# Linear attention in a ten-stage fp32 network: the low weights of the eight output gate chunks move from VectorE to GpSimd

**Profiler page.** The page is one execution under the profiler, slowest core; times in us unless marked ns, Lnnn a source line. Parts: engine busy times, 40 slices in busy tenths (PEclk is TensorE's granted clock), DMA queues, the critical chain, the costliest instruction groups (busy, mean ns, idle before and its releaser), DMA issues. The chain is left out here.

```text
span 1887.4 us, 28705 instructions
## 1 busy us (share of the span) xinstructions
PE 1850.1 (98%) x10480; PEld 1588.4 (84%) x10480; DVE 1300.5 (69%) x1861; ACT 1035.8 (55%) x1577; POOL 124.0 (7%) x119
## 2 busy tenths in 40 slices
PE   8999999999999999999999999999999999999998
PEld 7888778888888888788889887888888889989886
DVE  5775696777577657867765865777765657766864
ACT  5554686655456545865544454666465543435553
POOL 1000000000000001200000000104310112100000
PEclk9999999999999999999999999999999999999999
DMA  6665444566576665246655565544135654346553
GB/s 195 192 191 189 139 152 145 183 184 196 189 246 193 201 189 167 90 139 191 199 194 178 174 196 172 171 141 119 56 113 170 186 169 140 115 135 190 178 179 123
DMA packets 215660, 314.78 MB, mean 167 GB/s; under 512 B 16658, under 2 KB 115192, under 8 KB 215552
## 3 DMA queue, kind: packets, MB, share of 16 engines
q1 hardware_dynamic: 212704, 306.76, 51.8%
q0 software_dynamic: 2784, 6.52, 1.1%
q10 hardware_dynamic: 64, 0.02, 0.0%
HBM read 312.18 MB, written 3.16 MB: 167 GB/s over the span
## 5 line engine op out<-in xcount | busy, mean ns | idle before, releaser
L2421 DVE TENSOR_TENSOR w_lo<-w_raw,w_hi 128x1024 fp32r<-128x1024 f32 (+1 forms) x565 | 675.8, 1219 | 317.9 <-ACT w_hi L1654 315.9
L1654 ACT ACTIVATE w_hi<-w_raw 128x1024 fp32r<-128x1024 f32 (+1 forms) x589 | 606.9, 1045 | 410.6 <-PE acc L872 266.2
L867 PE MATMUL acc<-w_hi,norm_both 128*128 128x512 f32 (+1 forms) x1280 | 321.8, 394 | 1.0 <-DVE norm_both L2440 1.0
L867 PEld LDWEIGHTS acc<-w_hi,norm_both 128*128 128x128 f32 x1280 | 234.0, 188 | 49.8 <-issue 1.7
L867 PE MATMUL acc<-w_hi,inner_hi 128*128 128x512 f32 (+1 forms) x880 | 271.0, 389 | 1.5 <-DVE inner_lo L2440 1.5
L867 PE MATMUL acc<-w_hi,inner_lo 128*128 128x512 f32 (+1 forms) x880 | 266.6, 384 | 0.0
L872 PE MATMUL acc<-w_lo,inner_hi 128*128 128x512 f32 (+1 forms) x880 | 230.3, 383 | 0.0
L987 PE MATMUL acc<-norm_both,w_hi 128*128 128x512 f32 x704 | 223.5, 399 | 2.7 <-issue 2.3
L867 PEld LDWEIGHTS acc<-w_hi,inner_lo 128*128 128x128 f32 x880 | 164.6, 188 | 31.1
L872 PEld LDWEIGHTS acc<-w_lo,inner_hi 128*128 128x128 f32 x880 | 164.2, 188 | 30.9
L867 PEld LDWEIGHTS acc<-w_hi,inner_hi 128*128 128x128 f32 x880 | 161.0, 188 | 29.6 <-issue 1.7
(11 more groups left out here) (377 smaller groups left out, 2148.4 us busy)
## 6 DMA issues: line engine op xcount, KB each, us to landing
w_raw<-in_ffn_w_gu SPq DMA_DIRECT2D x352, 256.0 KB, 3.7
w_raw<-in_ffn_w_down SPq DMA_DIRECT2D x88, 512.0 KB, 4.6
w_raw<-in_pool_w_in SPq DMA_DIRECT2D x64, 512.0 KB, 4.5
w_raw<-in_gdn_w_in SPq DMA_DIRECT2D x48, 512.0 KB, 4.0
w_raw<-in_pool_w_out SPq DMA_DIRECT2D x32, 512.0 KB, 4.3
w_raw<-in_mla_w_in SPq DMA_DIRECT2D x26, 512.0 KB, 4.4
w_raw<-in_gla_w_in SPq DMA_DIRECT2D x24, 512.0 KB, 3.8
w_raw<-in_diff_w_in SPq DMA_DIRECT2D x24, 512.0 KB, 4.2
```

Source lines behind the costliest of these rows:

```text
L867: pe.matmul(acc_of(g, i, part, tok, 0, w), t[:, tile * SEQ + tok * P:tile * SEQ + (tok + 1) * P], b_hi, start=t is hi and k + kk == 0, sto ...
L1654: act.activation(slot(w_hi, g, i, p, 0, n), slot(w_raw, g, i, p, 0, n), ACT.Copy).then_inc(S["rounded"], 1)
L2421: dve.tensor_tensor(slot(w_lo, g, i, p, 0, n), slot(w_raw, g, i, p, 0, n), slot(w_hi, g, i, p, 0, n).bitcast(F32), ALU.subtract).then_inc( ...
```

**Starting point.**

- median of 3 runs: 1888.55 us (1886.71 to 1888.64)
- profiled execution: its own time, its span: 1889.21 us, 1887.4 us
- TensorE busy (matmul): 1850.1 us (98%)
- VectorE busy: 1300.5 us (69%)
- ScalarE busy: 1035.8 us (55%)
- GpSimd busy: 124.0 us (7%), of it 58.5 us in 24 low parts (L685)
- mean granted clock of TensorE: 0.997 of full speed
- gla stage: about 202 to 325 us from the span's start

**Computes.**

```python
def gla_mixer(h, w_in, w_gate2, b_gate, o_norm_g, w_out):
    proj = h @ w_in
    q, k, v, g, lr = jnp.split(proj, [...], axis=-1)      # g: 1024 columns
    lr_f, lr_b = lr[..., :16], lr[..., 16:]
    la_f = heads(log_sigmoid(lr_f @ w_gate2[0] + b_gate[0]) / 16)
    la_b = heads(log_sigmoid(lr_b @ w_gate2[1] + b_gate[1]) / 16)
    # b = cumsum(log_a);  o_i = sum_j (q_i * exp(b_i - b_j)) . k_j v_j, both directions
    o_f = gla_chunked(qh, kh, vh, la_f, False)
    o_b = flip(gla_chunked(flip(qh), flip(kh), flip(vh), flip(la_b), True))
    o = rms_norm((o_f + o_b).transpose(0, 2, 1, 3), o_norm_g).reshape(B, S, GLA_V) * silu(g)
    return o @ w_out
```

**Change tried.** The name `gla.g` joins the products whose low parts GpSimd makes. VectorE's helper returns at once for such a product, GpSimd's program of the gla stage makes the eight low parts (two blocks of four chunks) after its loads of constants, and TensorE and the loads wait for GpSimd's count of chunks in place of VectorE's.

```diff
-POOL_SPLITS = ('gdn.gate', 'diff.v')
+POOL_SPLITS = ('gla.g', 'gdn.gate', 'diff.v')
...
             def gla():
...
                 consts("gla", "gla")
+                low_chunks(G["gla.g"], [(i, p) for i in range(2) for p in range(G["gla.g"].n)])
```

**After the run.** The kernel needs nearly the same time, 0.38% more.

| | before | after |
|---|---|---|
| median of 8 runs each | 1888.83 us (1886.24 to 1889.73) | 1895.08 us (1893.31 to 1897.74) |
| ratio to before, 95% interval | | 1.0038 (1.0029 to 1.0046) |
| profiled execution: its time, its span | 1889.21 us, 1887.4 us | 1895.73 us, 1894.0 us |
| GpSimd busy | 124.0 us | 148.5 us |
| VectorE busy | 1300.5 us | 1307.6 us |

The kernel got slower by 6.3 us. All of it arises in the stretch that the change touches. From the start of level 0 to GpSimd's next load of constants, which marks the end of the gla stage, before took 324.35 - 248.01 = 76.3 us and after 330.69 - 248.11 = 82.6 us. From there to the end of the span both took 1563 us. (All times within a stage are those of one profiled execution.)

A forecast was written before the change was run, and what follows sets the result against it. VectorE was taken to set the pace where the change acts. GpSimd's stops of 19.4 us against 9.8 us saved gave 9.6 us net, less about 1.6 us: 8 us slower, 1896.5 us, between 1890.5 and 1900.0 us.

The forecast's parts named there:

- the mechanism: In the gla stretch, VectorE and GpSimd take turns on SBUF operands: 19.4 us of stops against 9.8 us saved.
- The size of the stops: In the gla stretch, each of GpSimd's eight low parts stops VectorE for up to 2.4 us, 19.4 us in all.
- the deduction: About 1.6 us taken off the stops, for masked copies reading PSUM beside GpSimd and turns that fall into a wait.
- The rest adds in full: Before levels 1 to 4 TensorE already waits for VectorE, so VectorE's remaining loss lengthens the kernel by 8 us.
- All four waits of TensorE go: Opposite case before levels 1 to 4: VectorE's chain gets shorter and TensorE's waits, 3.6 us in all, vanish.
- the way to the other side: Short operations slip between GpSimd's accesses, VectorE's chain shortens: 1884.8 us; chance 0.12 for faster by over 0.2%.
- the rival: The opposite case, VectorE relieved and TensorE's four waits gone: 1884.8 us; chance 0.12 for faster by over 0.2%.

**Why the prediction was right.**

The forecast was 1896.5 us, 8 us slower, and 1895.08 us was measured, 6.3 us slower. Slower was right, and so was the mechanism: GpSimd's low parts stop VectorE for longer than the low parts it gives away had taken.

**The main cause.** In these runs GpSimd's subtractions and copies and VectorE's operations with two operands in SBUF did not run at the same time; each held the other up. In this stage nearly all of VectorE's work has that form and TensorE waits for it. In the trace after the change, eight operations of VectorE are stretched, 15.9 us in all, for 9.8 us of low parts taken away. With GpSimd's eight low parts cut to one column and everything else left, the kernel took 1888.3 us, as long as before (ratio 1.0002), in place of 1.0038; with eight GpSimd subtractions added to the kernel before, whose results no product uses, it took 1904.8 us (ratio 1.0093). The Trainium skill (SBUF — State Buffer, section "SBUF: two separate sides") calls the port pair that VectorE and GpSimd share an exclusive lock, held for a whole instruction by whichever starts first. The stretched subtractions agree with an exclusive hold: 2.9 us for 0.68 beside a GpSimd subtraction of 2.4 us, 1.52 beside a copy of about 1 us.

**The size of the stops** is the term that was off. The prediction took eight stops of 2.4 us, 19.4 us, and took off 1.6 for masked copies and for turns that fall into a wait, so 17.8 us. Measured were 15.9. Five of the eight stops are 2.2 us long, not 2.4; the other three are 1.35, 1.5 and 2.0 us, because GpSimd got in beside a masked copy, while VectorE waited for ScalarE, or in a pause of 0.1 us between two operations. Eight times 2.2 are 17.6 us, so that the deduction was right in size (1.7 us) and the single stop was 0.2 us too long.

**"The rest adds in full"**, since TensorE already waits for VectorE, held. VectorE's net loss is 15.9 - 9.8 = 6.1 us, level 4 of the scores starts 6.3 us later than before, and the median moved by 6.3 us. TensorE's waits alone grew by less, from 3.6 to 7.8 us. The other 2.0 us it spent at a granted clock of 0.50 after its longest wait, 4.4 us, on work that took 5.05 us in place of 3.06. The prediction did not foresee this, and it probably did not matter: TensorE still had to wait for VectorE twice after it. That it cost nothing is argued from these waits of the one profiled execution; no run took the slow stretch away alone.

**"All four waits of TensorE go"** was the way to the other side, and 1884.8 us its time. As it was put, it was wrong even without GpSimd's work. With that work cut to one column three waits went, but the fourth was 2.0 us long, 1.4 us went to half clock behind it, TensorE waited 0.7 us for a held-up low part, and the time was that of before. With one column for half of the chunks only, VectorE was stopped for 7.5 us in place of the 9.8 us of low parts taken away, and still the kernel was no faster than before (1888.2 us, ratio 1.0009). So VectorE's net load decides the time where it grows, and not where it shrinks. With less load the wait before level 4 does not hang on how much VectorE has to do, but on a chain through ScalarE: level 2, exponentials, rounding of the next product's first chunk, its low part on VectorE, and only then the pair. In the trace of before this was hard to see, since VectorE came to that low part just when it was ready and stood 0.2 us for it. With one column and the pair moved in front of that low part, all waits of TensorE went and the kernel took 1884.55 us, ratio 0.998 (0.997 to 0.999), 4.0 us under the 1888.5 us of before on that chip. That this comes out near 1884.8 us is the rival's sum, but not its kernel: it took a move that the rival did not have, and the share of the move alone is not shown.

**What to carry to other kernels.**

Before work goes from VectorE to GpSimd, look at what VectorE does at that time, not at how busy GpSimd is. Where VectorE's operations had two SBUF operands and were on the path, VectorE paid for eight GpSimd subtractions of 2.4 us with 2.0 us each, so giving away 1.22 us of its own for each of them was a loss. When an engine's relief brings nothing, look for the item in its list that now waits, and see whether critical work stands behind it.

**What the runs showed of the hardware.**

- GpSimd mostly did not get in between VectorE's two-operand operations when these followed each other without a break: a subtraction of one column, ready at 242.03 us, ended at 251.48 us, just after VectorE had begun a masked copy from PSUM; with GpSimd's subtractions added to the kernel before, the first of them showed from 239.41 us on and ended at 254.46 us, after the masked copy at 252.13 us. Once in, and with more work queued, GpSimd alternated with VectorE operation by operation.
- There were exceptions. In the one-column kernel with the pair of level 4 moved forward, two one-column subtractions ended within 0.5 and 0.6 us, each right behind a two-operand operation of VectorE that was the first after a pause or a masked copy (242.30 to 243.53 us and 256.44 to 257.12 us). What decides between the two cases is open.

```profile
243.11 0.47 POOL L687 TENSOR_TENSOR w_lo<-w_raw,w_hi 128x1 fp32r<-128x1 f32 x1 [0.86 <-ACT w_hi L1657]
...
256.59 0.58 POOL L687 TENSOR_TENSOR w_lo<-w_raw,w_hi 128x1 fp32r<-128x1 f32 x1 [0.58 <-ACT w_hi L1657]
```

- The masked copies, which have an operand in PSUM, were not stretched beside GpSimd's work (0.77 to 0.79 us for two).
- The clock fell after waits of TensorE that were not long: after 1.95 us (with one column: 1.4 us lost at half clock, with no later wait to hide it; and again after 1.95 us with copies in place of subtractions), 2.6 us (with subtractions added, before level 4) and 3.3 us (with one column for half of the chunks). After the 2.3 us before level 4 in the trace of the change it did not fall, nor after the four waits of 0.7 to 1.3 us in the trace of before.
- It also fell without any wait. In the trace of the change TensorE worked without a pause from 205 us on, the last 3.7 us with matmuls of 32 rows, and from 215.8 to 219.0 us the granted clock was 0.58, so that eight matmuls took 3.37 us; in the trace of before the same eight took 2.11 us at 1.00. The one-column kernel with the pair moved shows the same fall at the same place (0.59). So these traces do not show that a wait alone decides it.
